# The key mask of latent attention as a 97th contraction row of queries and keys

**Trace summary.** One profiled execution on the slowest core, in us unless ns is written; L12 is line 12 of the kernel. 1 busy time (PEld: TensorE's weight loads), 2 busy tenths in 40 slices (PEclk: granted clock), 3 DMA queues, 4 the chain that ended last, 5 costly groups with the idle time before them and its releaser, 6 DMA issues.

```text
span 1468.7 us, 18562 instructions; the slowest of 8 cores (1434.6 to 1468.7 us)
## 1 busy us (share of the span) xinstructions
PE 1413.1 (96%) x7642; PEld 1156.5 (79%) x7642; DVE 846.6 (58%) x1359; ACT 603.4 (41%) x1025; POOL 3.6 (0%) x8
## 2 busy tenths in 40 slices
PE   4899999999989999999999999999999999999998
PEld 2688888888858664457879999989999997656996
DVE  4866656665582435445566666556444346655886
ACT  4322223222243445533454334344343335455775
POOL 0000000000000000000000000000000000000000
PEclk8999999999999978877999999999999999989999
DMA  9686686686671300000237666653443444362793
GB/s 307 225 285 223 211 273 217 197 290 240 238 257 58 120 12 0 1 8 0 91 132 257 221 220 210 211 202 115 146 169 127 138 166 147 115 208 87 247 341 114
DMA packets 50013, 250.61 MB, mean 171 GB/s; under 512 B 5961, under 2 KB 8713, under 8 KB 32777
## 3 DMA queue, kind: packets, MB, share of 16 engines
q1 hardware_dynamic: 49929, 249.43, 50.3%
HBM read 248.28 MB, written 1.13 MB: 170 GB/s over the span
## 4 chain that ended last, share of the span: by engine, by line
PE 91%; DVE 4%; ACT 3%; issue 1%; DMA 1%; SPq 0%; DVEq 0%; ACTq 0%
PE ps L1235 56%; PE ps L1303 4%; PE ps L1248 3%; PE ps L1262 3%; PE ps L1273 3%; PE ps L1349 2%; PE ps L1543 2%; PE ps L1614 2%; PE ps L1520 2%; PE ps L1669 1%; DVE first_cols L801 1%; PE ps L1530 1%; ACT w_hi L297 1%; PE ps L1694 1%; PE ps L1522 1%; PE ps L1595 1%
## 5 line engine op out<-in xcount | busy, mean ns | idle before, releaser
L305 DVE TENSOR_TENSOR w_lo<-w_raw,w_hi 128x1024 fp32r<-128x1024 f32 (+2 forms) x296 | 317.5, 1114 | 393.1 <-ACT w_hi L297 393.0
L297 ACT CAST w_hi<-w_raw 128x1024 fp32r<-128x1024 f32 (+2 forms) x296 | 270.3, 960 | 580.1 <-PE ps L1235 515.5
L1235 PE MATMUL ps<-hx_hi,w_hi 128*128 128x308 f32 (+2 forms) x1016 | 339.8, 334 | 1.1 <-DVE w_lo L305 1.1
L1235 PE MATMUL ps<-hx_lo,w_hi 128*128 128x308 f32 (+2 forms) x1016 | 339.7, 334 | 0.0
L1235 PE MATMUL ps<-hx_hi,w_lo 128*128 128x308 f32 (+2 forms) x1016 | 339.7, 334 | 0.0
L1235 PEld LDWEIGHTS ps<-hx_hi,w_hi 128*128 128x128 f32 x1016 | 191.1, 188 | 16.4 <-DVE w_lo L305 1.6
L1235 PEld LDWEIGHTS ps<-hx_hi,w_lo 128*128 128x128 f32 x1016 | 191.1, 188 | 14.9
L1235 PEld LDWEIGHTS ps<-hx_lo,w_hi 128*128 128x128 f32 x1016 | 191.1, 188 | 14.9
L1235 PE MATMUL ps<-hh_hi,w_hi 128*128 128x308 f32 (+1 forms) x528 | 177.0, 335 | 0.0
L1235 PE MATMUL ps<-hh_lo,w_hi 128*128 128x308 f32 (+1 forms) x528 | 177.0, 335 | 0.0
L1235 PE MATMUL ps<-hh_hi,w_lo 128*128 128x308 f32 (+1 forms) x528 | 177.0, 335 | 0.0
(11 more groups left out here) (291 smaller groups left out, 1871.5 us busy)
## 6 DMA issues: line engine op xcount, KB each, us to landing
w_raw<-in_ffn_gu SPq DMA_DIRECT2D x66, 1024.0 KB, 6.5
ada_ring<-in_ada_w SPq DMA_DIRECT2D x128, 512.0 KB, 6.7
w_raw<-in_ffn_dn SPq DMA_DIRECT2D x48, 704.0 KB, 5.1
more_raw<-in_last_gu SPq DMA_DIRECT2D x15, 1024.0 KB, 8.4
first_cols<-in_ada_first SPq DMA_DIRECT2D x8, 1024.0 KB, 26.3
w_raw<-in_even_in SPq DMA_DIRECT2D x8, 1024.0 KB, 6.2
w_raw<-in_last_gu SPq DMA_DIRECT2D x7, 1024.0 KB, 6.8
w_raw<-in_odd_in SPq DMA_DIRECT2D x6, 1024.0 KB, 6.0
```

The source lines that it names most:

```text
L297: nc.scalar.copy(w_hi[:, c % SPLIT, part], raw(c)[:, part]).then_inc(hi_done, 1)
L305: nc.vector.tensor_tensor(w_lo[:, c % SPLIT, part], raw(c)[:, part], w_hi[:, c % SPLIT, part], ALU.subtract).then_inc(lo_done, 1)
L1235: ins = nc.tensor.matmul(out, w, a[:, k0 + t, 0:n], start=first and t == 0 and w is wh and a is hi, stop=last and t == tiles - 1 and w is wl)
```

**Starting point.**

| | before |
|---|---|
| median of 3 runs | 1477.06 us (1472.18 to 1491.3) |
| profiled execution | 1470.44 us |
| its span, slowest core (core 1) | 1468.7 us |
| TensorE busy | 1413.1 us (96%) |
| VectorE busy | 846.6 us (58%) |
| ScalarE busy | 603.4 us (41%) |
| GpSimd busy | 3.6 us, 8 instructions |
| share of the mean granted TensorE clock, core 1 | 0.959 |
| score products (L1520, L1522) | first starts at 548.4 us, last at 641.4 us |

**Reference program.**

```python
def _attend_block(qb, k, v, scale, sink):
    s = jnp.einsum('bhgqd,bhkd->bhgqk', qb, k).astype(jnp.float32) * scale
    if sink is None:
        p = jax.nn.softmax(s, axis=-1)
...
def even_mixer(...):
...
    k = jnp.concatenate([kv[..., :MLA_NOPE],
                         jnp.broadcast_to(keys_kr[:, None], (bsz, MLA_HEADS, t_keys, MLA_ROPE))], -1)
    attn = dense_attend(q[:, :, None], k, kv[..., MLA_NOPE:], MLA_QK ** -0.5)[:, :, 0]
```

**Change tried.** The two score products contract over 97 rows. Row 96 of all queries is filled with 1.0, and row 96 of each of the four key slots holds the mask for the 256 cached keys and 0.0 for the others, written once by GpSimd behind its copies and ahead of `kr_placed`. The mask product of each unit is gone.

```diff
             pool.wait_ge(kr_ready, 1)
             pool.wait_ge(r_cols, 1)
+            pool.wait_ge(const_made, 2)
             for slot in range(4):
-                ins = nc.gpsimd.tensor_copy(k96[NOPE:MLA_QK, slot], krr[NOPE:MLA_QK, :])
+                nc.gpsimd.tensor_copy(k96[NOPE:MLA_QK, slot], krr[NOPE:MLA_QK, :])
+            ins = nc.gpsimd.memset(q96[MLA_QK:MLA_QK + 1], 1.0)
+            for slot in range(4):
+                nc.gpsimd.memset(k96[MLA_QK:MLA_QK + 1, slot, PAST:], 0.0)
+                ins = nc.gpsimd.tensor_copy(k96[MLA_QK:MLA_QK + 1, slot, 0:PAST], mask_s[MLA_QK:MLA_QK + 1, W:])
             ins.then_inc(kr_placed, 1)
...
                     bank, slot = 2 * (u % 2), 2 * (h // 2 % 2) + h % 2
-                    query = q96[0:MLA_QK, h, b * TB:(b + 1) * TB]
-                    nc.tensor.matmul(ps[0:TB, bank, :], query, k96[0:MLA_QK, slot, 0:512], start=True, stop=False)
-                    nc.tensor.matmul(ps[0:TB, bank, 0:PAST], ident_b[0:TB, 0:TB], mask_s[0:TB, W:], start=False, stop=True)
-                    nc.tensor.matmul(ps[0:TB, bank + 1, 0:KEYS - 512], query, k96[0:MLA_QK, slot, 512:KEYS], start=True,
+                    rows = slice(0, MLA_QK + 1)
+                    query = q96[rows, h, b * TB:(b + 1) * TB]
+                    nc.tensor.matmul(ps[0:TB, bank, :], query, k96[rows, slot, 0:512], start=True, stop=True)
+                    nc.tensor.matmul(ps[0:TB, bank + 1, 0:KEYS - 512], query, k96[rows, slot, 512:KEYS], start=True,
                                      stop=True).then_inc(e_scores, 1)
```

**Effect.** Change in run time: -0.53%.

The changed kernel takes 1469.97 us (median of 21 runs) against 1479.58 us for the kernel before (21 runs beside them): a ratio of 0.9947, with a 95% interval of 0.9924 to 0.9971. That is 7.8 us less, 4.3 to 11.2 us by the interval; the medians of all 21 runs lie 9.6 us apart.

A forecast was written before the change was run, and what follows sets the result against it. TensorE was taken to bound latent attention's loop of 24 units; 24 times 0.13 us of mask product, 3.1 us, came off 1477.1 us, with GpSimd's additions hidden, giving 1474 us, range 1466 to 1481 us.

The forecast's parts named there:

- the sum: Latent attention's loop: 24 units times 0.13 us of mask product, 3.1 us less, with nothing taking it back inside the loop.
- TensorE sets the pace in latent attention's loop: Latent attention's loop: TensorE busy 39.52 of 40 us, so dropping a unit's 0.13 us mask product from 3.93 us saves time.
- The 97th row is free: Score products in latent attention's loop: a 97th contraction row costs nothing, as streamed columns stay 512 and 256.
- GpSimd's additions are hidden: GpSimd before the loop: 6.0 us more, done at about 542.1 us; queries' last copy ends at 548.4, some 6 us slack.
- The prediction's way to a slower kernel: GpSimd before the loop: additions take 18 us, three times the estimate; loop starts 5.7 us later, time 1479.7 us.

**Why the prediction was right in sign and range and too small in size.**

The prediction gave 1474 us with a range of 1466 to 1481 us, 3.1 us under the 1477.1 us of the kernel before. Measured were 1469.97 us, inside the range, and a change clear of noise: 7.8 us less (4.3 to 11.2), where the sum said 3.1. The range was five times as wide as the change, since three times of the kernel before lay 19 us apart, so lying inside it says little of the mechanism. The mechanism in the loop was right; what the loop's gain does to the slowest core was not foreseen.

- **TensorE sets the pace in latent attention's loop, so leaving out 24 mask products of 0.13 us saves their time there: right.** A unit (the work on one head and one block of 104 queries) went from 3.93 to 3.81 us and the loop from 93.0 to 90.1 us. With the product issued four times in each unit the loop took 102.1 us and the kernel 0.53% more than before.
- **The 97th row is free: right.** The product over 512 keys has a median of 701 ns with either number of rows. With the mask product put back beside the 97th row the kernel had the time of before (ratio 1.0032, 0.9990 to 1.0074).
- **GpSimd's additions are hidden: right.** The fills and copies that write the 97th row were estimated at 6.0 us; they take 543.45 - 537.97 = 5.5 us and end 6.5 us before the first score product can start. The kernel before with the product simply left out, without additions and row, had the same gain (ratio 0.9942, 0.9909 to 0.9975). The prediction's way to a slower kernel, additions three times as long, didn't come about.
- **The sum of 24 times 0.13 us = 3.1 us for the whole kernel: right for the loop (2.9 us), mis-sized for the time (7.8 us).** The sum took for granted that all later stages shift as they are. They do not, since the time is that of the slowest of eight cores, and which core is slow is decided in part in the windowed attention of the second layer. TensorE waits 1.52 us there, the granted clock falls from 1.00 to 0.50 on 44 of 48 profiled cores, and it stays low for 3 to 51 us; in each execution that had stretches of 30 us or more, such a core ended last.

The main cause of the measured outcome is the missing product of 24 units, 2.9 us of TensorE's time in the loop. The gain on top of it goes with fewer cores in the tail behind that wait: 38 of 304 core spans above 1472 us before, none of 112 after. The evidence is the wait filled with eight products that nobody reads: against the kernel before, that same kernel so filled took 12.1 us less (ratio 0.9918) and the changed one so filled had a ratio of 0.9915. The clock then stayed at 1.00 behind the wait, no core span lay above 1472 us, and the difference between the two kernels shrank from 7.8 us to 0.4 us by the ratios and 2.1 us by the medians. With 24 such products issued ahead of the loop in the changed kernel, the loop kept its 90.0 us and the kernel's time was that of before (1.0005, 0.9970 to 1.0040), so the excess doesn't seem bound to the products' place.

Two things stay open. Why cores that arrive some 3 us earlier should meet the wait at a kinder moment was not settled. Only the moment of the fall and the length of the stretch were seen to go together, and the profiled executions don't show fewer long stretches: 2 of 16 cores without the mask product, 9 of 32 with it. And part of the excess may come from another stage: on cores 4 and 5 of the changed kernel the stretch at a granted clock of 0.81 around latent attention ended near 666 us, on the same cores of the kernel before near 701 us, worth by estimate 35 x 0.19 = 7 us to those two. Core 5 is a case of it: with 30.7 us at 0.50 it still had a span of only 1469.2 us. The clock was released that early also in the profiled executions with the product left out and with the product four times, on two cores each, so it isn't bound to the change, and no run isolates it.

The profiled pair itself was a poor witness: the profiled execution of before had no core with a stretch of 30 us or more at 0.50 and lay 9 us below its kernel's median.

**What to carry to other kernels.**

In this loop a product back to back with others on TensorE cost its columns at the granted clock (0.13 us for 256 at 0.81), and folding the mask into a spare contraction row removed it for nothing. On many cores, count the gain as it reaches the slowest core: look at the granted clock of every core in every stage, for a core that waits in a dense matmul stage can pay many times the wait behind it. Filling one wait of 1.5 us made the kernel before 12.1 us faster, four times the 2.9 us that the change took out of the loop.

**What the runs showed of the hardware that was not expected.**

- A wait of 1.5 us between matmuls was followed by 3 to 51 us at a clock of 0.50 on 44 of 48 profiled cores, with TensorE busy for all of the windows shown, and by no fall on the other 4. With the wait filled, the clock stayed at 1.00 behind it on all 16 profiled cores.
- Around latent attention 50 of the 64 profiled cores of all eight kernels run at 0.81 for some 160 to 200 us, but for short falls to 0.50. The Trainium skill, page "TensorE: Matmul & The Clock Gate", section "Seeing it yourself", tells of a limiter for peak current that takes a whole die to 13/16 of the clock. The level agrees (13/16 is 0.8125). The extent does not, and the measurement decides: here it was pairs of cores. In the profiled execution of before, cores 0 and 1 of the first die ran at 0.81, while cores 2 and 3 of it were at 1.00 but for 3 to 7 us at 0.50 at a time, and spanned 1440.7 and 1434.6 us against 1465.8 and 1468.7 us.
- In the changed kernel GpSimd, on a single partition, took 2.17 us for a fill of 2496 fp32 elements, 0.52 us for one of 512 and 0.39 us for a bf16 to fp32 copy of 256.
